# Second FFN matrix as seven block products, each group's output at once, four plain pairs

### Which function is being tuned?

```python
h2 = _rmsnorm(x, g_fn)
gt, up = jnp.split(h2 @ w_fi, 2, axis=-1)
x = x + (jax.nn.silu(gt) * up) @ w_fo
...
y = _rmsnorm(x, g_final)
```

### What does the change do?

Both matrices now run in one list of rounds. A round of kind "in" makes one hidden tile, as before; a round of kind "out" makes two output tiles of one group by the same seven products, with the group's hidden tiles split into a first half and a second half (the rows of the inner 2x2 blocks) and sums of hidden tiles built by VectorE, each tile's as it comes. The groups are 8, 6 and 8, plain pairs are four. There is one set of weight blocks instead of two. The four out rounds of a group follow directly on its last in round; in the first of them product P5 (of S1 and T1) comes ahead of P3 of the round before, and P2 waits for the group's second-half tiles. The squares of the final norm come two rows at a time. GpSimd's subtraction for the hidden tiles goes over to VectorE. The core of the diff:

```diff
-GROUPS = (8, 8, 6)
+GROUPS = (8, 6, 8)
...
-PLAIN = 3
+PLAIN = 4
...
+for _g, _n in enumerate(GROUPS):
+    while _q < FT - PLAIN and tile_of(_q)[0] == _g:
+        ROUNDS.append(("in", _q))
+        _q += 1
+    OUT_AT.append(len(ROUNDS))
+    ROUNDS += [("out", _g, _m) for _m in range(KT // 2)]
+NR = len(ROUNDS)
+FIRSTS = [sum(_n // 2 for _n in GROUPS[:_g + 1]) for _g in range(len(GROUPS))]
+SECONDS = [sum(_n // 2 for _n in GROUPS[:_g + 1]) for _g in range(len(GROUPS))]
...
+            def second_sums_tile_hi(i):
+                _, g, k = place_of(i)
+                act.wait_ge(second_sum, 2 * (seconds_before(i) + 1))
+                act.activation(hid_a[:, 2:5, 0, k, :], hid_a32[:, 2:5, 1, k, :], ACT.Copy).then_inc(second_sums_hi, 1)
...
+            plain_hi(7)
+            hi_a11_a12(0)
+            plain_silu(3)
+            for i in range(NR):
+                last_turn = i in OUT_AT
+                if i:
+                    snap_u3(i - 1)
+                if i == 0:
+                    snap_p1(i)
+                    hi_s2(i)
+                    hi_s1_s3(i)
+                else:
+                    hi_s1_s3(i)
+                    snap_p1(i)
+                    hi_s2(i)
+                if last_turn:
+                    pair_silu(i - 1)
+                    second_tile_hi(i - 1)
+                    second_sums_tile_hi(i - 1)
+                    hi_a22_s4(i)
+                if i + 1 < NR:
+                    hi_a11_a12(i + 1)
+                if not last_turn:
+                    hi_a22_s4(i)
+                if is_in(i - 1) and not last_turn:
+                    pair_silu(i - 1)
+                snap_u2(i)
...
+            def product(i, done, rows_, cols_, bank_, first):
+                at = 3 * (i % 2) + bank_
+                of = ccols if is_in(i) else chid
+                kh = half_of(i)
+                for k in range(kh):
                     for wp, cp_ in ((0, 0), (0, 1), (1, 0)):
+                        last = pe.matmul(ps[:, at, 0:HALF], wrows(rows_, wp)[:, k * P:k * P + P], of(cols_, cp_)[:, k, :],
                                          start=(first and k == 0 and wp == 0 and cp_ == 0),
...
+            def of_tiles(i, sem_, counts):
+                if i in OUT_AT:
+                    pe.wait_ge(sem_, counts[OUT_AT.index(i)])
...
+            def p2(i):
+                of_input(i, 2)
+                of_tiles(i, second_lo, SECONDS)
+                product(i, "P2", "A12", "B21", 1, True)
+            def p6(i):
+                pe.wait_ge(s2_lo, i + 1)
+                pe.wait_ge(snapped, 3 * i + 1)
+                of_input(i, 3)
+                of_tiles(i, second_sums_lo, SECONDS)
+                product(i, "P6", "nS2", "nT2", 0, False)
+            def p5(i):
+                pe.wait_ge(s1_s3_lo, i + 1)
+                if i == 0:
+                    pe.wait_ge(slot_read[1], C_NORM + 2)
+                of_input(i, 4)
+                product(i, "P5", "S1", "T1", 2, True)
...
+            for i in range(NR):
+                p1(i)
+                if i:
+                    p4(i - 1)
+                if i in OUT_AT:
+                    p5(i)
+                    p3(i - 1)
+                    p2(i)
+                    p6(i)
+                else:
+                    p2(i)
+                    if i:
+                        p3(i - 1)
+                    p6(i)
+                    p5(i)
+                p7(i)
+            p4(NR - 1)
+            p3(NR - 1)
             pe.wait_ge(sq_added, SQ1 + 2 * KT)
...
             def plain_scale(p):
                 dve.wait_ge(slot_read[PLAIN_SLOTS[p][1]], PLAIN_FREE[p][1] + 1)
+                steps.on(dve.scalar_tensor_tensor(hid_a32[:, 0, 1, p, :], hf[:, p % 2, 0:HALF], -1.0, rs[:, 0:HALF],
+                                                  ALU.mult, ALU.mult))
+                dve.tensor_tensor(hid_a32[:, 3, 1, p, :], hf[:, p % 2, HALF:T], rs[:, HALF:T], ALU.mult)\
+                    .then_inc(plain_product, 1)
...
+            def gate_right(i):
+                dve.wait_ge(p_done["P3"], i + 1)
+                dve.tensor_tensor(gate(i, 1), bank_of(i, 2), gate(i, 1), ALU.add).then_inc(gate_right_ready, 1)
...
+            def gated_tile(i):
+                where, g, k = place_of(i)
...
+                    dve.tensor_tensor(right, tmp[:, i % 2, 0:HALF], gate(i, 1), ALU.mult).then_inc(tile_ready, 1)
+                else:
+                    dve.tensor_tensor(left, bank_of(i, 0), gate(i, 0), ALU.mult).then_inc(set_free, 1)
+                    dve.scalar_tensor_tensor(right, tmp[:, i % 2, 0:HALF], -1.0, gate(i, 1), ALU.mult, ALU.mult)\
+                        .then_inc(tile_ready, 1)
...
+            def second_tile_sums(i):
+                _, g, k = place_of(i)
+                dve.wait_ge(tile_ready, ins_before(i + 1))
+                dve.wait_ge(set_free, i + 1)
+                dve.wait_ge(first_sum, (FIRSTS[g - 1] if g else 0) + k + 1)
+                dve.tensor_tensor(hid_a32[:, 2:4, 1, k, :], hid_a32[:, 2:4, 1, k, :],
+                                  hid_b32[:, 1, 1, k, :].unsqueeze(1).broadcast_to([P, 2, HALF]), ALU.add)\
+                    .then_inc(second_sum, 1)
+                dve.wait_ge(second_sum, 2 * seconds_before(i) + 1)
+                dve.tensor_tensor(hid_a32[:, 4, 1, k, :], hid_b32[:, 0, 1, k, :], hid_a32[:, 2, 1, k, :], ALU.add)\
+                    .then_inc(second_sum, 1)
+            def second_tile_lo(i):
+                _, g, k = place_of(i)
+                dve.wait_ge(second_hi, seconds_before(i) + 1)
+                dve.wait_ge(second_sum, 2 * seconds_before(i) + 2)
+                dve.tensor_tensor(hid_b[:, 0:2, 1, k, :], hid_b32[:, 0:2, 1, k, :], hid_b[:, 0:2, 0, k, :].bitcast(F32),
+                                  ALU.subtract).then_inc(second_lo, 1)
+            def second_sums_tile_lo(i):
+                _, g, k = place_of(i)
+                dve.wait_ge(second_sums_hi, seconds_before(i) + 1)
+                dve.tensor_tensor(hid_a[:, 2:5, 1, k, :], hid_a32[:, 2:5, 1, k, :],
+                                  hid_a[:, 2:5, 0, k, :].bitcast(F32), ALU.subtract).then_inc(second_sums_lo, 1)
...
+            def x_of_p1_u2(i):
+                dve.wait_ge(x_p2, outs_before(i + 1))
+                dve.wait_ge(snapped, 3 * i + 2)
+                row_ = x[:, 2 * ROUNDS[i][2], :]
+                dve.tensor_tensor(row_, row_, hf[:, i % 2, :], ALU.subtract).then_inc(x_step, 1)
...
+            for i in range(NR):
+                last_turn = i in OUT_AT
+                sums_1_3(i)
+                if is_in(i - 1):
+                    up_right(i - 1)
+                elif is_out(i - 1):
+                    x_of_u3(i - 1)
+                sum_2(i)
+                if last_turn:
+                    lo_s1_s3(i)
+                sum_4(i)
+                if is_out(i - 1):
+                    x_of_p5(i - 1)
+                lo_s2(i)
+                if is_out(i - 1):
+                    x_of_p4(i - 1)
+                if not last_turn:
+                    lo_s1_s3(i)
+                if is_out(i - 1):
+                    x_of_p1_u2(i - 1)
+                if i == 0:
+                    plain_up(3)
+                    plain_scale(3)
+                    dve.wait_ge(plain_product, PLAIN)
+                    steps.settle()
+                if last_turn:
+                    gate_right(i - 1)
+                    gated_tile(i - 1)
+                    second_tile_sums(i - 1)
+                    second_tile_lo(i - 1)
+                    second_sums_tile_lo(i - 1)
+                    lo_a22_s4(i)
+                    x_of_p2(i)
+                elif is_in(i):
+                    gate_left(i)
+                else:
+                    x_of_p2(i)
+                if i < PLAIN:
+                    first_tile_sum(i)
+                if i + 1 < NR:
+                    lo_a11_a12(i + 1)
+                if is_in(i - 1) and not last_turn:
+                    gate_right(i - 1)
+                    lo_a22_s4(i)
+                    gated_tile(i - 1)
+                    if place_of(i - 1)[0] == "second":
+                        second_tile_sums(i - 1)
+                        second_tile_lo(i - 1)
                     else:
+                        dve.wait_ge(tile_ready, ins_before(i))
+                        dve.wait_ge(set_free, i)
+                        first_tile_sum(place_of(i - 1)[2])
+                elif is_out(i - 1):
+                    x_of_p3(i - 1)
+                    lo_a22_s4(i)
+                elif i == 0:
+                    lo_a22_s4(i)
+                if is_in(i - 1) and place_of(i - 1)[0] == "second" and not last_turn:
+                    second_sums_tile_lo(i - 1)
+                elif is_in(i - 1) and not last_turn:
+                    first_tile_lo(firsts_before(i - 1), place_of(i - 1)[2])
+                if i < PLAIN:
+                    first_tile_lo(i, i)
...
+            def row_squares(j, rows_done):
```

(214 more changed lines are left out.)

594 lines of the change are left out of this document (197 added, 397 removed).

### Where does the old version spend its time?

How to read it: one execution, slowest core, us unless ns; L and a number is a source line. 1 busy time by engine, 2 the same in 40 slices (tenths; PEclk the granted TensorE clock), 3 DMA queues, 4 the chain that set the end, 5 groups by cost and what they waited for, 6 DMA issues and landing times.

```text
span 995.5 us, 18263 instructions
## 1 busy us (share of the span) xinstructions
PE 954.3 (96%) x6950; PEld 930.7 (93%) x6950; DVE 683.6 (69%) x1047; ACT 429.3 (43%) x606; POOL 150.5 (15%) x135
## 2 busy tenths in 40 slices
PE   5999989999999999999999999899999999999993
PEld 5999979999999999999999999799999999999993
DVE  6875778698789869776455579973278762477445
ACT  5633335346344523634733345553145551255442
POOL 4133042006003200600221000011001110001102
PEclk9988989999999999999999999999999999999997
DMA  6226511620442162042342223232222231132202
GB/s 187 84 64 145 89 43 54 233 85 23 164 162 64 53 233 85 21 151 77 123 137 83 79 70 107 86 117 95 85 86 85 86 127 64 65 103 99 90 8 95
DMA packets 24945, 97.25 MB, mean 98 GB/s; under 512 B 6800, under 2 KB 6944, under 8 KB 20400
## 3 DMA queue, kind: packets, MB, share of 16 engines
q1 hardware_dynamic: 23136, 78.01, 24.4%
q0 software_dynamic: 1744, 18.42, 5.9%
HBM read 84.03 MB, written 12.39 MB: 97 GB/s over the span
## 4 chain that ended last, share of the span: by engine, by line
PE 83%; DVE 9%; issue 2%; DMA 2%; ACT 2%; POOL 0%; SPq 0%; DVEq 0%; ACTq 0%
PE ps L1137 35%; PE ps L1404 20%; PE ps L1470 14%; PE ps L1382 3%; PE ps L1237 2%; DMA raw<-w_head_in 2%; PE ps L1261 2%; PE ps L1309 1%; DVE w_lo L1513 1%; PE ps L1247 1%; PE ps L1318 1%; DVE rs L1528 1%; DVE hf L1575 1%; ACT w_hi L722 1%; PE ps L1294 1%
## 5 line engine op out<-in xcount | busy, mean ns | idle before, releaser
L1137 PE MATMUL ps<-h_hi,w_hi 128*128 128x288 f32 x864 | 188.2, 300 | 2.1 <-DVE w_lo L1513 2.1
L1137 PE MATMUL ps<-h_lo,w_hi 128*128 128x288 f32 x864 | 185.6, 297 | 0.0
L1137 PE MATMUL ps<-h_hi,w_lo 128*128 128x288 f32 x864 | 185.5, 296 | 0.0
L722 ACT ACTIVATE w_hi<-raw 128x1024 fp32r<-128x1024 f32 x74 | 78.1, 1056 | 182.8 <-PE ps L1137 169.5
L1137 PEld LDWEIGHTS ps<-h_hi,w_hi 128*128 128x128 f32 x864 | 139.0, 190 | 4.4 <-issue 3.7
L1137 PEld LDWEIGHTS ps<-h_lo,w_hi 128*128 128x128 f32 x864 | 139.9, 190 | 0.0
L1137 PEld LDWEIGHTS ps<-h_hi,w_lo 128*128 128x128 f32 x864 | 139.8, 190 | 0.0
L1513 DVE TENSOR_TENSOR w_lo<-raw,w_hi 128x1024 fp32r<-128x1024 f32 x74 | 92.9, 1255 | 61.4 <-ACT w_hi L722 61.1
L1728 DVE SCALAR_TENSOR_TENSOR conv<-a_p,vec,conv x120 | 96.8, 807 | 0.2
L697 POOL TENSOR_TENSOR hid_lo<-hf,hid_hi 128x576 fp32r<-128x576 f32 x19 | 27.3, 1434 | 387.3 <-ACT hid_hi L1049 387.3
L1404 PE MATMUL ps<-cols_b,rest 128*128 128x288 f32 x456 | 67.5, 299 | 4.6 <-issue 4.6
(11 more groups left out here) (314 smaller groups left out, 1933.0 us busy)
## 6 DMA issues: line engine op xcount, KB each, us to landing
raw<-w_head_in SPq DMA_DIRECT2D x40, 512.0 KB, 3.5
raw<-w_fp_in SPq DMA_DIRECT2D x19, 1024.0 KB, 4.9
cs<-st_c_in POOLq DMA_DIRECT2D x4, 2048.0 KB, 9.4
c_s_out<-cs POOLq DMA_DIRECT2D x4, 2048.0 KB, 7.7
raw<-w_fo_in SPq DMA_DIRECT2D x8, 1024.0 KB, 4.8
x<-xT_in SPq DMA_DIRECT2D x16, 288.0 KB, 4.3
raw<-w_cgcv_in SPq DMA_DIRECT2D x8, 512.0 KB, 3.6
raw<-w_ga_in SPq DMA_DIRECT2D x8, 512.0 KB, 3.5
```

Source lines behind the costliest of these rows:

```text
L722: act.activation(w_hi[:, s, :], raw[:, s, :], ACT.Copy).then_inc(hi_ready, 1)
L1137: last = pe.matmul(ps[:, 2 * s + b, 0:HALF], wt[:, w, k * P:k * P + P], src[:, k, b * HALF:b * HALF + HALF], start=(k == 0 and wt is w_hi ...
```

### How long did it take before?

| | before |
|---|---|
| time, median of 3 runs | 994.28 us (990.76 to 995.89) |
| profiled execution: its own time, its span | 997.11 us, 995.5 us |
| PE busy | 954.3 us (96%) |
| PEld busy | 930.7 us (93%) |
| DVE busy | 683.6 us (69%) |
| ACT busy | 429.3 us (43%) |
| POOL busy | 150.5 us (15%) |
| mean granted clock of PE | 0.981 |

### What was predicted before the run?

TensorE was taken to set the time from the first block product to the last matmul. The terms -15.9 - 7 + 15.6 + 2 + 1 gave -4.3 us, so 990.0 us, range 979 to 1,000.

### Faster or slower?

Change in run time: +1.5%.

| | before | after |
|---|---|---|
| time, median of 4 runs each | 993.61 us | 1009.60 us (1006.45 to 1013.09) |
| ratio, 95% interval | | 1.0153 (1.0128 to 1.0177) |
| profiled execution: its own time, its span | 997.11, 995.5 us | 1008.98, 1007.4 us |
| mean granted clock of PE | 0.981 | 0.975 |

The account below looks back on a forecast made before the run.

Parts of the forecast that it names:

- 120 matmuls fewer, 15.9 us off: Second matrix's block products: 924 matmuls instead of 1,056, fourth plain pair adds 12; net 120 fewer, 15.9 us off.
- The start of the block products, 7 us off: Start of the block products: the extra plain pair gives TensorE work while VectorE prepares the inputs; 7 us off.
- Three turns at 5.2 us, 15.6 us: First out round of each group: about 4.2 us of idle TensorE plus 1 us for lower clock; 15.6 us added.
- VectorE's rounds, 2 us: Second-half tile rounds: VectorE near 11 us against TensorE's 11.1, first group also carries plain tiles; 2 us added.
- The tail, 1 us: End of the kernel: the tail squares two rows after the last product instead of one; 1 us added.
- The rival in the forecast: With one set of weight blocks, VectorE's eleven second-half rounds fall behind 1 us each: 1,000 us; slower had chance 0.23.

### Why was the prediction wrong?

The forecast was 990.0 us (979 to 1,000) and the time is 1009.6 us: slower, ratio 1.0153 (1.0128 to 1.0177), where faster was held likelier. The signs of the five terms were right. The term for the three turns was half of what they lost, and it decides: two things were left out of it or sized too small, how late VectorE comes to a turn and how long the clock stays low behind the waits.

**Main cause, shown.** Each of the three groups now begins its output with a round whose products need the group's last hidden tile, and the work on that tile is a serial chain over VectorE and ScalarE. This round is the turn. With it made like any other (its products read older data, all work kept) the kernel took 0.9887 (0.9844 to 0.9929) of the time before, against 1.0153: the turns cost about 26 us by the ratios and 24.3 us by the starts of the matmuls. The change without them would have brought 11 us; that kernel computes something else, so it prices the turns and is no way around them.

Point by point, in microseconds over full pace (0.132 us from one matmul's start to the next):

- *120 matmuls fewer, 15.9 us off.* Right: the page has 6,830 instead of 6,950, and the median distance of two starts is 0.132 us in both, 15.8 us.
- *The start of the block products, 7 us off.* Right: the loss there fell from 9.5 to 1.8 us, 7.7 us off. That the fourth plain pair did this, by giving VectorE time for the input blocks, is the forecast's reading and isn't shown: no run took the pair out alone.
- *Three turns at 5.2 us, 15.6 us.* This step failed: they lost 10.9, 9.5 and 12.0 us, 32.4 together, of which about 8 us stay when the turn is made like any other round. The wait of P2 itself was sized well, 4.2 forecast and 4.33 measured in each. Left out was that VectorE comes into a turn late, with the previous tile's subtractions still to do: P1 waited 3.0 us in the first turn for the low part of the last plain tile, and P5 waited 1.65 and 2.37 us in the others for the low parts of S1 and S3. Behind it stands a wrong size: VectorE's list in a round with a second-half tile was taken as near 11 us, level with TensorE's 11.1, and measured 11.98 us from one round's start to the next. Also left out were 0.5 us behind P6 each time. And the slow clock was priced at 1 us a turn: half clock was granted for 6.8, 3.4 and twice 3.4 us. With 32 matmuls that only fill P2's wait in each turn the clock stayed at 1.00 there and the kernel was 4.7 us faster (1.0106, 1.0080 to 1.0132), although it ran 96 matmuls more. The Trainium skill, TensorE: Matmul & The Clock Gate, Part 1, says the engine's clock is halved when it has been idle and returns once it is busy. These runs agree in the main, with 0.57 granted behind a wait of 2.37 us and 1.00 where the wait was filled.
- *VectorE's rounds, 2 us.* Too small: 3.9 us in the first group's rounds, where plain tiles ride along (its period is 13.0 us against 11.1); in the other groups' rounds outside the turns under 1 us.
- *The tail, 1 us.* Too small: 2.1 us. With two rows of squares on ScalarE instead of one TensorE waited 3.64 instead of 2.36 us for them, and the last four matmuls took 2.00 instead of 1.25 us at a granted clock below full.

**The rival in the forecast** (VectorE falls behind in the rounds until the time is 1,000 us) is half right. VectorE does fall behind, by 0.9 us (11.98 against 11.1) in a round with a second-half tile, and its lateness is part of what the turns cost. It is not the cause by itself: with the turn made ordinary, VectorE kept all its work and rounds of 12 us, and TensorE's waits were at most 0.85 us each until the final mean. Taking a subtraction of 1.1 us out of its rounds left the time at 1.0146 (1.0100 to 1.0191), but only shortened its round by 0.24 us, as a wait for the silu took the place; so what a truly shorter list would do for the waits before P1 and P5 stays open. Product P5, which needs S1, stands ahead of P3 in the turn and puts 1.6 us of matmuls and a wait of up to 2.4 us ahead of the very product that starts the chain. With P3 put ahead of P5 the time was 1.0091 (1.0060 to 1.0121), about 6 us less, though part of that may be the clock: the gain in its trace is all in the one turn that ran at full clock.

**One wait isn't the chain.** With only TensorE's reads of the last tile taken away, P2's 13.0 us of waits went, and P7 waited 3.4 to 3.8 us in each turn for a copy that ScalarE does behind the same silu: 1.0106 (1.0072 to 1.0139). In a kernel where each engine works down a fixed list, a chain reaches TensorE by data and by the order of every list.

### What carries over to other kernels?

Where a stage starts on what the stage before ends with, sum the serial chain between them, add how late each engine comes to it, and add the clock: with the slow stretch behind it a wait of 2.37 us cost TensorE 4.2 us here, and one of 4.33 us cost 6.1 to 6.6. Ask whether other work can stand there; before the change, products over finished tiles did, and that was worth more (24.3 us) than the 132 matmuls (17.4 us) that the block form of the second matrix saves. When a wait is removed to test it, move the work behind it too, or the next wait in another engine's list takes its place.

### What did the runs show of the hardware?

- Two-input subtractions on GpSimd slow VectorE when both read tiles in SBUF (seen where they were moved there from VectorE, which made the kernel 12 us slower): operations of 512 columns took 1.35 and 2.42 us instead of 0.68 and one of 1,024 columns 2.85 instead of 1.22, while one that reads a bank of PSUM stayed at 0.46 us. One of 1,024 columns that had begun 0.2 us before GpSimd's kept its 1.23 us. GpSimd itself took 2.32 us for 576 columns, against VectorE's 0.76. The Trainium skill, GPSIMD Engine Reference, 1. Specifications, says that GpSimd's way to SBUF is shared with VectorE and that they contend when VectorE has two SBUF inputs; these runs agree.
- An idle TensorE doesn't always lose its clock: with P3 ahead of P5, a wait of 3.5 us in the third turn was followed by matmuls at full pace, and in the changed kernel one of 2.37 us by 18 matmuls in 4 us at 0.57. The same wait of 3.0 us ahead of the first turn was followed by full pace in the changed kernel (27 matmuls in 4 us) and by half clock with P3 ahead of P5 (13 in 4 us). Over five kernels that didn't fill them, 14 of 15 last waits of a turn (2.7 to 4.3 us) were followed by half clock. So a forecast can only give such a stretch a chance, and a trace shows one outcome of it.
